# Attention pairs: a pair's values multiplied ahead of turning the next probabilities, and the matching copy ahead of scaling

### What does this kernel compute?

```python
# group A, 8 heads of 64: per head and query row
s = q @ k.T * Dh ** -0.5 + bias
p = exp(s - max) * count / sum          # count: how many of three patterns allow this key
o = p @ v
# group B, 4 heads: two score maps, values 128 wide
p1 = softmax(q1 @ k1.T * scale + bias); p2 = softmax(q2 @ k2.T * scale + bias)
o = (p1 - lam * p2) @ v
# after it
h = h + gate1 * (concat([o_a, norm(o_b)]) @ w_out)
```

### What was edited?

On TensorE, `pv(p - 1)` moves ahead of `turn_probs(p)`, and so, in rounds 6 to 13, also ahead of the modulation products. On ScalarE, the copy of the turned probabilities of pair p-2 moves ahead of the scaling of pair p-1 and ahead of the copy of modulation rows (rounds 6 and 15). VectorE's order stays. No instruction is added or dropped.

```diff
@@ ScalarE
                         e.then_inc(S["exp_ready"], 1)
+                if p >= 2:
+                    q = p - 2
+                    act.wait_ge(S["probs_turned"], q + 1)
+                    if q >= 2:
+                        act.wait_ge(S["pv_done"], q - 1)
+                    n = 4 if q < 8 else 2
+                    A(pT[:, q % 2, 0:n, :].rearrange("p a b -> p (a b)"), PTB[:, 0:n * P], ACT.Copy).then_inc(S["probs_copied"], 1)
                 if 1 <= p <= NP_:
                     q = p - 1
...
                     last.then_inc(S["probs_scaled"], 1)
                 if p in (6, 15):
                     copy_mod_rows(1 if p == 6 else 2)
-                if p >= 2:
-                    q = p - 2
-                    act.wait_ge(S["probs_turned"], q + 1)
-                    if q >= 2:
-                        act.wait_ge(S["pv_done"], q - 1)
-                    n = 4 if q < 8 else 2
-                    A(pT[:, q % 2, 0:n, :].rearrange("p a b -> p (a b)"), PTB[:, 0:n * P], ACT.Copy).then_inc(S["probs_copied"], 1)
@@ TensorE
                     scores(p + 2)
                 if p < 6:
                     mod_products(10 + p)
+                if p >= 1:
+                    pv(p - 1)
                 if p < 16:
                     turn_probs(p)
                 if 6 <= p < 14:
                     mod_products(10 + p)
                 if p == 8:
                     mod_columns(1)
-                if p >= 1:
-                    pv(p - 1)
                 if p == 15:
                     mod_columns(2)
```

### Where does the old version spend its time?

One profiled execution on the slowest core, in us unless ns is written; L12 is line 12 of the kernel. 1 busy time (PEld: TensorE's weight loads), 2 busy tenths in 40 slices (PEclk: granted clock), 3 DMA queues, 4 the chain that ended last, 5 costly groups with the idle time before them and its releaser, 6 DMA issues.

```text
span 1624.8 us, 16496 instructions
## 1 busy us (share of the span) xinstructions
PE 1256.3 (77%) x7090; PEld 689.4 (42%) x7090; DVE 403.2 (25%) x817; ACT 227.4 (14%) x443; POOL 51.8 (3%) x77
## 2 busy tenths in 40 slices
PE   7999899999999999997665565665566565565556
PEld 4776478888888889852111111111111111111111
DVE  4667654454133557430000000000000000000001
ACT  2324522122102231120000000000000000000001
POOL 1100000000000031000000000000000000000000
PEclk9999999999999999999778878788876887888888
DMA  9987868666544435589999999999999999999997
GB/s 374 218 225 288 330 225 293 233 233 236 203 155 144 137 112 208 202 320 428 429 427 428 428 428 428 428 427 427 428 428 427 430 426 428 429 427 428 427 428 303
DMA packets 110449, 545.21 MB, mean 336 GB/s; under 512 B 5836, under 2 KB 73292, under 8 KB 79660
## 3 DMA queue, kind: packets, MB, share of 16 engines
q1 hardware_dynamic: 104780, 521.69, 81.1%
q0 software_dynamic: 3328, 18.43, 3.0%
q10 hardware_dynamic: 2272, 4.07, 0.7%
HBM read 539.97 MB, written 4.19 MB: 335 GB/s over the span
## 4 chain that ended last, share of the span: by engine, by line
DMA 46%; PE 45%; DVE 4%; another core or an unknown queue 2%; ACT 2%; issue 1%; SPq 1%; DVEq 0%; ACTq 0%
DMA arena<-in_exp_w_dram 26%; DMA ring<-in_exp_w_dram 18%; PE L L1636 12%; PE L L1877 7%; PE X L2092 5%; PE L L1826 5%; PE X L1804 3%; PE X L2120 2%; PE L L1996 2%; PE L L1768 2%; DMA ring<-in_w_ada_dram 2%; PE L L1647 1%; PE X L1926 1%; DVE arena L1030 1%
## 5 line engine op out<-in xcount | busy, mean ns | idle before, releaser
L2092 PE MATMUL X<-arena,HR 128*32 128x512 f32 x1104 | 172.9, 759 | 103.8 <-DMA arena<-in_exp_w_dram 97.0
L1636 PE MATMUL L<-tok,ring 128*128 128x256 f32 x960 | 210.1, 380 | 1.2 <-ACT tok L618 0.7
L1636 PEld LDWEIGHTS L<-tok,ring 128*128 128x128 f32 x960 | 181.6, 190 | 32.9 <-issue 8.8
L2092 PE MATMUL X<-ring,HR 128*32 128x512 f32 x784 | 120.9, 746 | 78.1 <-DMA ring<-in_exp_w_dram 74.6
L2120 PE MATMUL X<-arena,HI 128*32 128x512 f32 x592 | 98.2, 786 | 62.3 <-DMA arena<-in_exp_w_dram 58.0
L1470 DVE TENSOR_TENSOR HR<-HR,X 128x512 f32<-128x512 f32 x16 | 11.0, 687 | 509.7 <-ACT HR L879 509.7
L2092 PEld LDWEIGHTS X<-arena,HR 128*32 128x32 f32 x1104 | 34.1, 124 | 229.8 <-DMA arena<-in_exp_w_dram 158.3
L1877 PE MATMUL L<-tok,ring 128*128 128x256 f32 x448 | 99.4, 379 | 0.3 <-ACT tok L732 0.3
L2092 PEld LDWEIGHTS X<-ring,HR 128*32 128x32 f32 x784 | 24.0, 122 | 168.6 <-DMA ring<-in_exp_w_dram 120.3
L1877 PEld LDWEIGHTS L<-tok,ring 128*128 128x128 f32 x448 | 84.3, 190 | 13.9 <-issue 3.1
L879 ACT ACTIVATE HR<-X 128x512 f32<-128x512 f32 x16 | 9.6, 597 | 526.3 <-PE X L2092 526.3
(11 more groups left out here) (378 smaller groups left out, 1314.6 us busy)
## 6 DMA issues: line engine op xcount, KB each, us to landing
arena<-in_exp_w_dram SPq DMA_DIRECT2D x105, 2048.0 KB, 49.6
ring<-in_exp_w_dram SPq DMA_DIRECT2D x69, 2048.0 KB, 49.6
ring<-in_w_in_dram SPq DMA_DIRECT2D x34, 1024.0 KB, 5.6
tok<-in_exp_w_dram SPq DMA_DIRECT2D x17, 2048.0 KB, 50.1
ring<-in_w_ada_dram SPq DMA_DIRECT2D x24, 1024.0 KB, 8.9
ring<-in_w_up_dram SPq DMA_DIRECT2D x22, 1024.0 KB, 7.8
arena<-in_ada_w_dram POOLq DMA_DIRECT2D x15, 1024.0 KB, 7.1
ring<-in_w_down_dram SPq DMA_DIRECT2D x11, 1024.0 KB, 6.3
```

The lines of the kernel that those rows point to most:

```text
L1636: last = MM(L[:, j % 4, m * T:m * T + T], w[:, k, m * P:m * P + P], src(k), start=(k == 0), stop=(k == KT - 1))
L2092: last = MM(X[CAP * j:CAP * j + CAP, w, :], xe[:, k % 2, k // 2, :], mslot(g, u)[:, j * 512:j * 512 + 512], start=(k == 0), stop=(k == KT ...
```

### What were the times without the change?

| what | value |
|---|---|
| time, median of 3 | 1626.91 us (1626.02 to 1628.16) |
| profiled execution: time / span | 1626.69 us / 1624.8 us |
| TensorE matmul busy | 1256.3 us, 77% |
| VectorE busy | 403.2 us, 25% |
| ScalarE busy | 227.4 us, 14% |
| chain that ended last | DMA 46%, TensorE 45%, VectorE 4%, ScalarE 2% |
| attention on TensorE, first turn to first output projection | 150.72 to 196.02 us |

### Did it help?

The edit hardly moved the run time (+0.44%).

The kernel takes 1633.97 us after the change (median of 6 executions, 1633.61 to 1634.61), against 1626.51 us before (median of 6 beside them). The ratio is 1.0044 with a 95% interval of 1.0032 to 1.0055: slower by 7.5 us.

What follows compares the result with a forecast made beforehand. TensorE was taken to bound the attention, with its delay reaching the end in full. Rounds 6 to 13 +8, rounds 2 to 5 +1.5, tail +0.7, wait gone -1.3: sum +8.9 us, giving 1635.8 us, range 1631 to 1639.

Steps and rivals of the forecast that it cites:

- The pace: Attention: TensorE sets the pace, its chain of waits almost gapless, so the stage's gain or loss reaches the end in full.
- The wait: Attention on TensorE: values can start 1.35 us after the scores, once VectorE's maximum and output copy are done.
- The rounds: Attention: rounds 6 to 13 take 4.0 us against 3.03, +8 us in all; rounds 2 to 5 together +1.5 us.
- The gain: Attention, round 6: the turn of pair 5 no longer waits behind ScalarE's modulation-row copy, giving back 1.30 us.
- The tail: Attention after the last scores: values, turn and copy follow each other closely, adding about 0.7 us.
- The other side: VectorE's output copy in time: only ScalarE-copy waits go, 1.30 us and a like one; chances 0.03 faster, 0.06 within 0.2%.

### Why was the prediction right?

The main cause: each round p of TensorE now runs scores (of pair p+2), values (of pair p-1), turn (of pair p). With the values directly behind the scores, TensorE waits in each of rounds 6 to 13 for 1.37 us, and in rounds 2 to 5, where 1.0 us of modulation products stand between, for 0.37 us, until VectorE has copied the output of the pair before out of the one PSUM tile; VectorE does that only behind the maximum, which needs the scores that TensorE has just made. Twelve such waits take 12.4 us. Against them, six waits of the turn for ScalarE's copy, 4.3 us together, are gone; the attention grew by 7.8 us and the kernel by 7.5. With the output copied ahead of the maximum and the change otherwise whole, the kernel took 1622.23 us in place of 1633.97; the same swap on the kernel before took 1625.85 us in place of 1626.53, a difference that can't be told from none. So the swap repairs what the change broke and is not shown to be a gain by itself.

- **The pace.** The prediction said that TensorE paces the attention, with the chain of waits running through it almost without a gap, and that its delay reaches the end whole. The second half held: from the first output projection to the end it was 1428.8 us before, 1428.7 us after, and 1428.6 to 1429.4 us in five further kernels whose attention took from 41 to 55 us. The first half was too strong: added up from its pieces, the chain before lies on TensorE for 30 of the 45 us of the attention, and for 15 us on ScalarE, VectorE and the hops between engines. The sum didn't suffer, since it went by the measured length of a round.
- **The wait.** It was worked out as 1.35 us from the end of the scores, by VectorE's maximum, output copy and a hop of 0.14 us from the end of the copy to the values; the trace has 1.36 to 1.37 us. With the 1.0 us of products put between scores and values in rounds 6 to 13 too, and the values still ahead of the turn, it fell to 0.37 us there, and the kernel took 1626.98 us (one execution): it is the cover that counts and not the order of values and turn. The Trainium skill, page "Trainium Architecture — The Big Picture", section "Inside one NeuronCore", says that each engine has an instruction stream of its own and that the engines meet only through semaphores; the trace agrees: VectorE sat idle for 1.88 us, with the output to be copied ready before 182.5 us, and copied it at 185.24 us, behind the maximum that its stream names first.
- **The rounds.** A round of group B (pairs 8 to 15) was put at 4.0 us and took 3.89; the stretch from the scores of round 6 to those of round 13 was put 8 us longer and grew by 28.69 - 21.19 = 7.5 us. Rounds 2 to 5 were put at +1.5 us together and show 4 waits of 0.37 us.
- **The gain.** The wait of 1.30 us behind the copy of the modulation rows did go. Up to the scores of round 6 the attention took 166.59 - 150.20 = 16.39 us after and 166.83 - 150.72 = 16.11 us before, 0.28 us more, against 1.5 - 1.3 = 0.2 us predicted. With ScalarE's part of the change alone, the copy of the turned probabilities ahead of scaling, the kernel took 1624.40 us against 1626.79, a small gain.
- **The tail.** This term was mis-sized: +0.7 us was predicted from the last scores to the output projection, and it measured 8.04 us against 8.00 before. The tail took on two waits, 1.37 us for the output copy and 0.47 us for ScalarE's copy, but it also lost one of 1.46 us, a turn that had stood behind ScalarE's second copy of modulation rows; the sum gave back only the first such wait, of 1.30 us, although the way to the other side named both. This term, with the half microsecond too much in rounds 6 to 13, is most of why 1635.8 us was forecast and 1633.97 measured. Another 0.4 us is that the forecast started from 1626.91 us, and the kernel before measured 1626.51 us beside the change. The stage itself grew by 53.12 - 45.30 = 7.8 us and the median by 7.5; its start moved between 149.75 and 150.72 us from one profile to another, so a difference of that size is not explained further.
- **The other side.** The way to about 1624 us was that VectorE's output copy comes in time, so that only two waits on ScalarE's copies go. It didn't come in time in the change; made to, by copying the output ahead of the maximum, it gave 1622.23 us. There all six waits of the turn for ScalarE's copy are gone, 4.3 us and not only the two, 2.8 us, against 1.3 us of waits of the values for that copy; the attention is 4.0 us shorter than before, and the last 1.0 us of that is not explained.

### What carries over to other kernels?

Before two steps of one engine change places, look at what each of them waits for on other engines and at what stood between: a step moved forward loses its cover, and a wait that no row of the old profile shows comes to light (here 1.37 us eight times, and 0.37 us four times where some cover was left). Where a buffer has only one copy, and the engine that fills it wants it back next, the engine that empties it should do so before it turns to work that depends on the one that is waiting; here a 0.28 us copy per round, put ahead of a step that was waiting anyway, was worth 11.7 us. In the kernel before, where nothing waited for the buffer, the same swap brought nothing that could be told from none. A change of order on one engine is to be read together with the fixed orders of its partners.

### What was not expected?

ScalarE's part of the change alone (the copy ahead of scaling, with TensorE's order as before) is a gain that can be told from none: 1624.40 us, ratio 0.9986 (0.9976 to 0.9996), with 1.8 us less in the attention, where most of what the shorter waits give was expected to be taken up again. And the whole change, with VectorE's output copy put ahead of the maximum, makes a kernel 4.6 us faster than before (1622.23 against 1626.79 us). Its rounds 9 to 12 take (183.71 - 173.64) / 4 = 2.52 us on average from scores to scores, where the kernel before took (188.02 - 176.53) / 4 = 2.87 us. How much each of TensorE's and ScalarE's parts brings when that swap is there was not separated.
